# Threshold search with two small operations a set, and all the attention masks built between the first attention jobs

### What does this kernel compute?

```python
rel = relu(einsum('bthd,bsd->bths', qi, ki))
score = einsum('bths,bth->bts', rel, wi) * idx_scale
score = where(allowed, score, -inf)          # chunk-causal
top_val, top_idx = lax.top_k(score, 256)
logits = einsum('bthd,btkhd->bthk', q, k[top_idx]) * HEAD_DIM ** -0.5
logits = where(isfinite(top_val), logits, -inf)
attn = einsum('bthk,btkhd->bthd', softmax(logits), v[top_idx])
...
h = x + concatenate([attn, sgu], -1) @ w_out
y = h + (silu(hn @ w_gate) * (hn @ w_up)) @ w_down     # d_ff = 2816
```

### What does the change do?

Three things change.

- The search keeps one candidate, `cand`, instead of `key`, `flip` and `cand`. After the counts, `judge` writes the bit tried, where the count is too low, into `add`; `turn_bits` ors the next bit to it and xors the sum into the candidate. So a set takes two small operations a round where it took three (`judge`, `keep`, `propose`): four a round for both sets instead of six, in 31 rounds.
- The last count of a round comes behind the last small operation, and the counts wait for an operation further back (`base - 1` where it was `base`, for the first). Three small operations of the setup go too.
- No mask is built ahead of the attention. The seven are built within jobs 1, 3, 5, 7, 9, 11 and 13.

```diff
--- before.py
+++ after.py
@@ -202,7 +202,7 @@
         vsq = [tiny(4) for _ in range(2)]
         vrs = [tiny(4) for _ in range(2)]
         nmr = [tiny(4) for _ in range(2)]
-        key, flip, cand, add = (tiny(8).bitcast(U32) for _ in range(4))
+        cand, add = (tiny(8).bitcast(U32) for _ in range(2))
         cnt, need = tiny(8), tiny(8)
         bits = tiny(33).bitcast(U32)
         bitf = tiny(32)
@@ -453,8 +453,8 @@
             return sum(kc_slot(x) == kc_slot(u) for x in range(u + 1))
 
 
-        EARLY_MASKS = 5
-        MASK_JOBS = {4 * i: EARLY_MASKS + i for i in range(NS - EARLY_MASKS)}
+        EARLY_MASKS = 0
+        MASK_JOBS = {2 * i + 1: EARLY_MASKS + i for i in range(NS - EARLY_MASKS)}
         KC_END = PACKS[-1] + 1
         OUT_PIECES = {KC_END + 5 * i + 2: first_piece[NC] + i for i in range(8)}
         MIX_LAG = 4
@@ -1593,28 +1593,24 @@
 
             kth = cand.bitcast(F32)
 
-            def count(j, done):
-
-
+            def count(j, done, side=None):
+
+                x = (j if side is None else side) % 2
                 o, S = SC_OFF[SCORE_TILES[j]], S_REAL[SCORE_TILES[j]]
                 dve.wait_ge(sel, done)
-                dve.tensor_scalar(dump[j % 2][:, 0:S], scores[:, o:o + S], kth[:, j:j + 1], None, ALU.is_ge,
+                dve.tensor_scalar(dump[x][:, 0:S], scores[:, o:o + S], kth[:, j:j + 1], None, ALU.is_ge,
                                   ALU.add, accum_out=cnt[:, j:j + 1]).then_inc(sel, 1)
 
             def judge(r, b, done):
 
                 dve.wait_ge(sel, done)
-                dve.tensor_scalar(add[:, r], cnt[:, r], TOPK - 0.5, bitf[:, ds(b, 1)], ALU.is_ge,
+                dve.tensor_scalar(add[:, r], cnt[:, r], TOPK - 0.5, bitf[:, ds(b, 1)], ALU.is_lt,
                                   ALU.mult).then_inc(sel, 1)
 
-            def keep(r, done):
+            def turn_bits(r, b, done):
+
                 dve.wait_ge(sel, done)
-                dve.tensor_tensor(key[:, r], key[:, r], add[:, r], ALU.bitwise_or).then_inc(sel, 1)
-
-            def propose(r, b, done):
-
-                dve.wait_ge(sel, done)
-                dve.scalar_tensor_tensor(out=cand[:, r], in0=key[:, r], scalar=bits[:, ds(b, 1)], in1=flip[:, r],
+                dve.scalar_tensor_tensor(out=cand[:, r], in0=add[:, r], scalar=bits[:, ds(b, 1)], in1=cand[:, r],
                                          op0=ALU.bitwise_or, op1=ALU.bitwise_xor).then_inc(sel, 1)
 
             dve.wait_ge(bits_loaded, 32)
@@ -1624,51 +1620,46 @@
                 n_sel[0] += 1
             dve.wait_ge(sel, n_sel[0])
 
-            link(dve.tensor_scalar(key[:, 0:NS], cnt[:, 0:NS], TOPK - 0.5, bitf[:, 0:1], ALU.is_ge, ALU.mult))
-            link(dve.tensor_scalar(flip[:, 0:NS], cnt[:, 0:NS], TOPK - 0.5, float(0x7FFF0000), ALU.is_lt, ALU.mult))
+            link(dve.tensor_scalar(cand[:, 0:NS], cnt[:, 0:NS], TOPK - 0.5, float(0x7FFF0000), ALU.is_lt, ALU.mult))
             link(dve.tensor_scalar(add[:, 0:NS], cnt[:, 0:NS], TOPK - 0.5, float(0xFFFF), ALU.is_lt, ALU.mult))
-            link(dve.tensor_tensor(flip[:, 0:NS], flip[:, 0:NS], add[:, 0:NS], ALU.bitwise_or))
-            link(dve.tensor_scalar(flip[:, 0:NS], flip[:, 0:NS], bits[:, 0:1], None, ALU.bitwise_or))
-            propose(slice(0, NS), 1, n_sel[0])
-            n_sel[0] += 1
-
-
+            link(dve.tensor_tensor(cand[:, 0:NS], cand[:, 0:NS], add[:, 0:NS], ALU.bitwise_or))
             SET_A, SET_B = slice(0, 4), slice(4, NS)
-            PER = NS + 6
-
-            def bit_round(b, base):
-
-
-                count(0, base)
+            PER = NS + 4
+            judge(SET_A, 0, n_sel[0])
+            turn_bits(SET_A, 1, n_sel[0] + 1)
+            n_sel[0] += 2
+            dve.wait_ge(sel, n_sel[0])
+
+            def bit_round(b, base, side):
+
+
+                count(0, base - 1, side)
                 judge(SET_B, b - 1, base)
-                count(1, base + 1)
-                keep(SET_B, base + 2)
-                count(2, base + 3)
-                propose(SET_B, b, base + 4)
-                count(3, base + 5)
-                count(4, base + 6)
-                judge(SET_A, b, base + 7)
-                count(5, base + 8)
-                keep(SET_A, base + 9)
-                count(6, base + 10)
-                propose(SET_A, b + 1, base + 11)
+                count(1, base, side + 1)
+                turn_bits(SET_B, b, base + 2)
+                count(2, base + 1, side + 2)
+                count(3, base + 3, side + 3)
+                count(4, base + 5, side + 4)
+                judge(SET_A, b, base + 6)
+                count(5, base + 6, side + 5)
+                turn_bits(SET_A, b + 1, base + 8)
+                count(6, base + 7, side + 6)
 
 
             for b0, b1, c in ((1, 5, 4), (5, 13, 5), (13, 19, 6), (19, 31, None)):
                 base0 = n_sel[0]
                 with dve.Fori(0, (b1 - b0) // 2) as m:
                     for r in range(2):
-                        bit_round(m * 2 + (b0 + r), m * (2 * PER) + (base0 + r * PER))
+                        bit_round(m * 2 + (b0 + r), m * (2 * PER) + (base0 + r * PER), b0 + r)
                 n_sel[0] += (b1 - b0) * PER
                 if c is not None:
                     for i in range(first_piece[c], first_piece[c + 1]):
                         piece_lo(dve, i)
-            bit_round(31, n_sel[0])
+            bit_round(31, n_sel[0], 31)
             n_sel[0] += PER
             judge(SET_B, 31, n_sel[0])
-            keep(SET_B, n_sel[0] + 1)
-            propose(SET_B, 32, n_sel[0] + 2)
-            n_sel[0] += 3
+            turn_bits(SET_B, 32, n_sel[0] + 1)
+            n_sel[0] += 2
             dve.wait_ge(sel, n_sel[0])
 
             def mask(j):
```

### What does the profiler show before the change?

The page is one execution under the profiler, slowest core; times in us unless marked ns, Lnnn a source line. Parts: engine busy times, 40 slices in busy tenths (PEclk is TensorE's granted clock), DMA queues, the critical chain, the costliest instruction groups (busy, mean ns, idle before and its releaser), DMA issues.

```text
span 1541.5 us, 28199 instructions
## 1 busy us (share of the span) xinstructions
PE 1333.8 (87%) x10108; PEld 870.3 (56%) x10108; DVE 778.8 (51%) x1498; ACT 541.1 (35%) x1058; POOL 289.7 (19%) x384
## 2 busy tenths in 40 slices
PE   5967898989972046789998999999999999999998
PEld 3443344444442035566545666666666667888887
DVE  4325689999999975995334222222222222222013
ACT  3647876533364035885222222221222221111001
POOL 4872445583682000000000000000000000000001
PEclk9979999999995578999998999999999999999999
DMA  5221011021112000103341111101111103420002
GB/s 189 77 61 43 1 41 55 16 84 48 50 48 62 0 1 15 56 16 110 96 140 58 55 55 55 38 17 54 54 54 54 54 20 131 125 76 21 1 28 85
DMA packets 58808, 86.65 MB, mean 56 GB/s; under 512 B 6512, under 2 KB 40336, under 8 KB 58736
## 3 DMA queue, kind: packets, MB, share of 16 engines
q1 hardware_dynamic: 53328, 75.07, 15.2%
q10 hardware_dynamic: 4848, 8.99, 1.6%
q0 software_dynamic: 560, 1.61, 0.4%
HBM read 72.34 MB, written 13.31 MB: 56 GB/s over the span
## 4 chain that ended last, share of the span: by engine, by line
PE 59%; issue 17%; DVE 16%; ACT 4%; DMA 2%; POOL 2%; DVEq 1%; SPq 0%; POOLq 0%; ACTq 0%
PE PS L1077 31%; PE PS L1122 14%; PE PS L1042 5%; PE PS L814 4%; DVE RW L1601 4%; DVE RW L1718 2%; DVE RW L1707 2%; DVE RW L410 1%; DVE RB L1566 1%; PE PS L940 1%; DMA RW<-in_w_down 1%; PE PS L963 1%; DVE RW L1684 1%; PE PS L993 1%; DVE small L1617 1%
## 5 line engine op out<-in xcount | busy, mean ns | idle before, releaser
L1077 PE MATMUL PS<-RA,RW 128*128 128x352 f16 x2880 | 429.8, 313 | 0.0
L1077 PEld LDWEIGHTS PS<-RA,RW 128*128 128x128 f16 x2880 | 281.8, 98 | 147.8
L814 PE MATMUL PS<-RW,RA 128*128 128x512 f16 (+1 forms) x1512 | 303.6, 362 | 3.7 <-DVE RW L410 3.6
L1122 PE MATMUL PS<-RW,RB 128*128 128x256 f16 x2112 | 231.4, 273 | 1.7 <-DVE RA L1884 1.7
L814 PEld LDWEIGHTS PS<-RW,RA 128*128 128x128 f16 (+1 forms) x1512 | 138.2, 103 | 152.2 <-issue 10.5
L1122 PEld LDWEIGHTS PS<-RW,RB 128*128 (+1 forms) x2112 | 206.3, 98 | 26.5 <-issue 2.6
L1601 DVE TENSOR_SCALAR_CACHE_REDUCE RW<-RB,small 128x384 f16<-128x384 f32 (+6 forms) x224 | 219.3, 991 | 1.1
L644 POOL TENSOR_TENSOR small<-small 128x1 f32<-128x1 f32 x27 | 5.5, 205 | 1052.6 <-ACT RW L1505 713.1
L1840 DVE SCALAR_TENSOR_TENSOR RW<-PS,RW 128x352 f32<-128x352 f32 x66 | 34.6, 525 | 291.1 <-ACT RW L1478 291.1
L1478 ACT ACTIVATE RW<-PS 128x352 f32<-128x352 f32 x66 | 30.6, 464 | 317.8 <-PE PS L1077 317.8
L940 PE MATMUL PS<-RB,RA 128*128 128x512 f16 (+3 forms) x208 | 47.6, 334 | 70.8 <-DVE small L1707 70.7
(11 more groups left out here) (176 smaller groups left out, 1616.8 us busy)
## 6 DMA issues: line engine op xcount, KB each, us to landing
RS<-in_w_gate SPq DMA_DIRECT2D x22, 512.0 KB, 4.6
RW<-in_w_up SPq DMA_DIRECT2D x22, 512.0 KB, 5.4
RB<-in_x_prompt SPq DMA_DIRECT2D x16, 512.0 KB, 4.7
RS<-in_w_in SPq DMA_DIRECT2D x16, 512.0 KB, 4.2
RS<-in_w_down SPq DMA_DIRECT2D x10, 512.0 KB, 4.7
RW<-in_w_down SPq DMA_DIRECT2D x10, 512.0 KB, 5.2
RS<-in_w_out SPq DMA_DIRECT2D x8, 512.0 KB, 3.8
h_scratch<-RW ACTq DMA_DIRECT2D x8, 512.0 KB, 5.5
```

Source lines behind the costliest of these rows:

```text
L814: last = pe.matmul(bank(b)[:, 0:w], xnT[:, ds(t, 1), k, s, :].squeeze(1), wt[wbuf(c)][:, k * w:(k + 1) * w], start=(k == 0 and i == 0), st ...
L1077: last = pe.matmul(bank(2 * z + q)[:, 0:TC], wt[:, o:o + P], hnT[:, k, s, tc * TC:(tc + 1) * TC], start=(k == 0 and x == 0), stop=(k == KT ...
L1122: last = pe.matmul(bank(4 + par(dc, rep))[0:rows, 0:256], actT[:, f, s, ds(t * P, rows)], wt[dc % 2][:, f, :], start=(f == 0 and i == 0), ...
```

### How long did it take before?

| | |
|---|---|
| time, median of 3 runs (lowest, highest) | 1544.69 us (1543.28, 1549.49) |
| the profiled execution's own time | 1543.35 us |
| its span in the profile | 1541.5 us |
| PE busy | 1333.8 us (87%) |
| DVE (VectorE) busy | 778.8 us (51%) |
| ACT (ScalarE) busy | 541.1 us (35%) |
| POOL (GpSimd) busy | 289.7 us (19%) |
| mean granted clock of TensorE | 0.947 |
| chain that ended last, by engine | PE 59%, issue 17%, DVE 16%, ACT 4%, DMA 2%, POOL 2% |

### Did it help?

The kernel now needs 1.3% less time.

| | before | after |
|---|---|---|
| median of 4 runs (lowest, highest) | 1543.99 us (1542.81, 1549.49) | 1525.24 us (1523.96, 1526.41) |
| span of the profiled execution | 1541.5 us | 1522.1 us |
| VectorE busy | 778.8 us | 760.5 us |
| mean granted clock of TensorE | 0.947 | 0.951 |

The ratio is 0.9871, 95% interval 0.9846 to 0.9897: faster by 1.3%, which is some 20 us; the two medians lie 18.75 us apart.

The account below looks back on a forecast made before the run. It took VectorE to bound the kernel between the projections and the attention. Savings of 19.5 us (search), 2 us (hidden waits) and 4 us (job 16's logits) sum to 25.5 us, giving 1519 us, range 1511 to 1529 us.

Parts of the forecast that it names:

- the search: VectorE's search before the attention: fewer small operations and a moved last count save 19.5 us, ending it near 491 us.
- the placement: Masks moved into jobs 1 to 13: mostly neutral, with 2 us from hidden waits and 4 us from job 16's logits.
- undisturbed rounds: In the search's 31 rounds: two `keep` gone (0.24) and the last count moved (0.13) save 0.37 us each, 11.5 us.
- a stretch of small operations beside another engine: In the search: something, probably GpSimd, stretches small operations by 0.2 us; sixty-two fewer save 12.8 us, counted as 8.
- GpSimd as what stretches: In the search: GpSimd probably makes the mean `keep` last 367 ns where an undisturbed one lasts 160.
- small waits hidden behind the masks: In the attention jobs: two jobs are ready behind each mask, which hides small waits; estimated 2 us.
- computing job 16's logits behind the last mask: In job 13: TensorE computes job 16's logits in 4.08 us, bare before, now covered by the last mask; 4 us.
- The strongest way to the other side: In the sample's two jobs: low-clock bursts and mask stalls cost 30 us, giving 1554 us; chance of slower 0.02.

### Why was the prediction right: the search carried it, and the placement was over-sized?

The forecast was 1519 us (1511 to 1529), faster by 25.5 us; the measured 1525.24 us is faster by about 20 (18.75 between the medians). Direction, range and the main mechanism held.

**The main cause.** VectorE's search, with two small operations less a round and a looser order, takes 273.9 us where it took 292.5, and this gives nearly all of the gain. With the new search and the old placement of the masks the kernel took 1526.84 us, ratio 0.9884 (0.9860 to 0.9908), against 0.9871 (0.9846 to 0.9897) for the whole change. It can reach the end because TensorE stands idle until VectorE is through: in the trace after, TensorE's first attention matmul at 494.90 us still ends 8.94 us of waiting for VectorE.

**The search: forecast 19.5 us, measured 18.6.** It was 292.5 us and is 273.9. The forecast was 11.5 us from undisturbed rounds, 0.37 us each, and 8 us from a stretch of small operations beside another engine. Undisturbed rounds went from 7.33 to 6.96 us, exactly that. Their shares were taken wrongly: two `keep` were put at 0.24 us and the moved count at 0.13, but with two dummy operations put back in the new order a round took 7.11 us, so the operations are worth 0.15 and the order, its looser waits included, 0.22. Over all 31 rounds, disturbed ones with them, putting the two operations back lengthened the search by 10.9 us in one trace (9 us in the medians of the whole kernel); the other 7.7 us belong to the order and to the three small operations that left the setup. The rest of the 18.6 us beyond 31 x 0.37 = 11.5 is 7.1 us, forecast as 8. That remainder is what the disturbed rounds gain beyond it; VectorE's weight splits between the rounds, which went from 17.4 to 20.7 us, took about 3 us of it back.

**GpSimd as what stretches: named as probable, and shown.** In the trace before, one `keep` (the `or` of the old search, which the change drops) on 128x3 numbers lasts 1.08 us, and ends when the GpSimd operation beside it ends (start us, duration us; 406.70 + 1.27 = 407.97 and 406.91 + 1.08 = 407.99):

```profile
406.25 0.74 DVE L1601 TENSOR_SCALAR_CACHE_REDUCE RW<-RB,small 128x512 f16<-128x512 f32 x1
406.70 1.27 POOL L692 TENSOR_TENSOR RW<-RW 128x512 f32<-128x512 f32 x1 [1.20 <-ACT RW L1179]
406.91 1.08 DVE L1612 TENSOR_TENSOR small<-small 128x3 uint32<-128x3 uint32 x1
407.91 0.87 DVE L1601 TENSOR_SCALAR_CACHE_REDUCE RW<-RB,small 128x640 f16<-128x640 f32 x1
```

It is no single case: of the 190 small operations in that trace 66 last over 0.5 us, and all 66 end within 0.03 us of the end of a GpSimd operation. With most of GpSimd's rotary arithmetic on k and q left out of the kernel after, GpSimd's busy time from 225 to 485 us fell from 164 to 101 us, the small operations from 58.0 to 47.5 us and the search by 13.7 us, with the counts unchanged at 987 ns, and the kernel took 1513.27 us. The Trainium skill, "SBUF — State Buffer", section "Who interferes with whom", states the same split: a VectorE operation with two SBUF inputs contends with GpSimd's reads for a shared port, and a `tensor_scalar` can where its operands allow it, though not in the form that also writes an accumulator. This case's traces agree: the counts, which write one, have means between 986 and 991 ns in all eight kernels, while in the kernel before `judge`, a `tensor_scalar`, and `keep`, with two inputs, lasted up to 1.07 and 1.15 us against medians of 0.23 and 0.16.

**The placement: forecast 6 us, measured about nothing.** This is the step that failed. Alone, in the kernel before, it gave 1543.67 us, ratio 0.9993 (0.9979 to 1.0008), which excludes 6 us. The traces show 1.5 us between the end of the search and the scaling of job 17's probabilities, under either search (76.27 to 74.78 us with the old one, 75.60 to 74.07 with the new). The forecast had two terms.

- 2 us from small waits hidden behind the masks: not there. VectorE's idle time over the masks and jobs 0 to 15 is 3.6 us before (57.24 less 53.64 busy) and 3.9 us after (57.29 less 53.36). With six masks in a row ahead of the attention and only the last in job 13, the kernel took 1523.79 us, ratio 0.9863 (0.9847 to 0.9880), as fast as with all seven spread. There was next to nothing to hide: VectorE is busy for 93 to 94% of that stretch in both kernels and sets the pace of those jobs itself.
- 4 us from computing job 16's logits behind the last mask: the cover is real, its price was left out. The wait of 3.82 us ahead of job 16's maximum is gone. But job 17's logits may begin only when job 16's maximum is taken. TensorE, at work until 548.65 us, idles through the rest of the mask and through that maximum, and starts job 17's at the low clock. VectorE's two maxima and TensorE in the kernel after (first the end of its work behind the mask, then the same two-matmul step of job 17's logits at its first, third and last turn):

```profile
551.93 1.36 DVE L1698 CUSTOM_DVE_ANT_0 RW<-PS,RB 128x1152 f32<-128x1152 f32 x1
558.88 1.36 DVE L1698 CUSTOM_DVE_ANT_0 RW<-PS,RB 128x1152 f32<-128x1152 f32 x1 [4.86 <-PE PS L940]
...
548.26 0.39 PE L963 MATMUL PS<-ident,RW 128*128 128x128 f32 x2
553.35 1.03 PE L940 MATMUL PS<-RW,RA 128*128 128x512 f16 x2 [4.70 <-DVE small L1698]
...
555.25 1.06 PE L940 MATMUL PS<-RW,RA 128*128 128x512 f16 x2
...
558.19 0.59 PE L940 MATMUL PS<-RW,RA 128*128 128x512 f16 x2
```

  The step takes 1.03 to 1.06 us until 556 us and 0.59 us from 556.73 on. The granted clock is 0.56 from 553.35 to 556.67 and 1.00 from there to 559, so it goes from the lower level, 1.2 GHz, to the higher, 2.4; before, all turns of the step took 0.59 or 0.60 us. VectorE's wait for job 17's logits is 4.86 us, before 3.44; with the placement alone it was 6.08. The Trainium skill, "TensorE: Matmul & The Clock Gate", section "HAM oscillation — how this bites in real kernels", warns of such bursts parted by idle gaps, each of which starts slow; the trace agrees.

Which job holds the last mask does count. With the seven masks moved one job earlier, job 15's maximum, which job 16's logits wait for, stands behind the last mask. Those logits are then bare and at the low clock (a wait of 6.56 us), and from the end of the search to job 17 scaled pass 79.0 us where 74.1 did; that kernel took 1528.22 us, a median 3 us higher, with intervals that overlap. The loss expected there was 2 to 4 us, and the trace shows 5.

**What the prediction did not count:** the stretch ahead of the search ran 2.55 us longer in the trace after. No code of that stretch was edited, and eight traces range from 217.6 to 221.0 us there, the lowest of them with the new search. It is taken as scatter. It makes up a part of the distance from 1519 us in that trace; whether it does in the medians, one trace a kernel cannot say.

**The strongest way to the other side**, bursts at the low clock and stalls that eat the gain, exists in kind: from job 16's maximum to job 17 scaled the placement took back 2.3 us beside the new search (14.38 to 16.65) and 2.2 beside the old one (15.20 to 17.37), where 30 were needed. The prediction's 1554 us for this case is a slip: 1544.69 less 19.5 and plus 30 is 1555.

### What carries over to other kernels?

Where one engine alone stands between two stages, what a cheap operation removed from its loop saves there comes off the whole time: price it by the distance between the starts of its neighbours in an undisturbed turn, and add a part of the stretch that it shows beside GpSimd, but not its whole mean, as some of it passes to the neighbours. Order counts too: a long independent operation between the last small one and its first reader, with looser waits, gave 0.22 us a round here, more than the 0.15 of the two dropped operations. Work moved behind a wait that hides another engine's work pays only net of the clock, and here too little to measure: ask what TensorE does between the burst that is covered and the next one.

### What was not expected of the hardware?

- A GpSimd operation on 128x512 can hold a VectorE operation on 3 numbers a row for 0.9 us, while a VectorE count over 128x1056 is not slowed: all 32 of them took 1.30 or 1.31 us in the kernel before, 12 with GpSimd busy for over 90% of their time.
- Added small operations shared the hold: 62 more of them, each showing 347 ns, lengthened the search by 10.9 us in its trace, or 176 ns each.
- TensorE's logits of job 17 were slow for about 3.3 us (553.35 to 556.67) after an idle time of only 4.70 us, with 6.7 us of matmuls ahead of it (541.97 to 548.65). Of those only the last 2.4 us ran at the higher clock: the step takes 1.06 us at 544.66 and 0.59 from 546.32 on. With the placement alone the idle time was 5.15 us and the logits were slow for 5.5 us (569.71 to 575.23).
